# Attention with one more step between the turn of the probabilities and their value product, four homes for the turned probabilities, and ScalarE's copies of a step issued ahead of its exponents

**Profile.** The page is one execution under the profiler, slowest core; times in us unless marked ns, Lnnn a source line. Parts: engine busy times, 40 slices in busy tenths (PEclk is TensorE's granted clock), DMA queues, the critical chain, the costliest instruction groups (busy, mean ns, idle before and its releaser), DMA issues.

```text
span 2757.7 us, 48181 instructions
## 1 busy us (share of the span) xinstructions
PE 2591.9 (94%) x19513; PEld 2464.0 (89%) x19513; DVE 1230.9 (45%) x2123; ACT 924.4 (34%) x1680; POOL 67.3 (2%) x199
## 2 busy tenths in 40 slices
PE   6999999998898899999999999999888988999998
PEld 6999998986587789999989999989756977999998
DVE  4444325345736554442254442253456555444323
ACT  4222223224633532222232222232345435322221
POOL 1000000001100000000000000000111000000000
PEclk9999999999988999999999999999999989999999
DMA  6232323331023122333223233233311321232321
GB/s 179 85 91 84 99 84 94 117 122 32 18 91 100 30 71 84 91 89 95 71 67 91 84 93 89 78 102 117 106 33 39 92 77 31 84 90 85 98 84 64
DMA packets 383971, 229.80 MB, mean 83 GB/s; under 512 B 6636, under 2 KB 371198, under 8 KB 383840
## 3 DMA queue, kind: packets, MB, share of 16 engines
q1 hardware_dynamic: 378272, 206.59, 25.5%
q0 software_dynamic: 4368, 16.92, 1.8%
q10 hardware_dynamic: 1200, 4.46, 0.4%
HBM read 214.39 MB, written 18.79 MB: 85 GB/s over the span
## 4 chain that ended last, share of the span: by engine, by line
PE 84%; DVE 8%; ACT 4%; issue 2%; DMA 1%; DVEq 0%; SPq 0%; ACTq 0%
PE psum L625 71%; PE psum L846 4%; PE psum L681 3%; PE psum L600 3%; DVE w_lo L1343 2%; PE psum L865 2%; DVE x L1381 1%; PE psum L867 1%; ACT w_hi L1029 1%; PE psum L640 1%; ACT probs_t L1029 1%; DVE u_lo L1338 1%; DVE probs L1529 1%; DVE y_mix L1378 1%; DMA w_raw<-in_w_ffn_gu 0%
## 5 line engine op out<-in xcount | busy, mean ns | idle before, releaser
L625 PE MATMUL psum<-u_hi,w_hi 128*128 128x272 f32 x3840 | 817.3, 292 | 26.6 <-DVE w_lo L1343 14.2
L625 PE MATMUL psum<-u_lo,w_hi 128*128 128x272 f32 x3840 | 808.3, 289 | 0.0
L625 PE MATMUL psum<-u_hi,w_lo 128*128 128x272 f32 x3840 | 807.9, 289 | 0.0
L1029 ACT ACTIVATE w_hi<-w_raw 128x1024 fp32r<-128x1024 f32 (+1 forms) x336 | 376.6, 1121 | 1138.5 <-PE psum L625 1056.1
L625 PEld LDWEIGHTS psum<-u_hi,w_hi 128*128 128x128 f32 x3840 | 611.1, 190 | 31.1 <-DVE w_lo L1343 16.8
L625 PEld LDWEIGHTS psum<-u_lo,w_hi 128*128 128x128 f32 x3840 | 613.4, 190 | 0.0
L625 PEld LDWEIGHTS psum<-u_hi,w_lo 128*128 128x128 f32 x3840 | 609.1, 190 | 0.0
L1343 DVE TENSOR_TENSOR w_lo<-w_raw,w_hi 128x1024 fp32r<-128x1024 f32 (+1 forms) x336 | 436.4, 1299 | 361.4 <-ACT w_hi L1029 360.6
L625 PE MATMUL psum<-h_hi,w_hi 128*128 128x272 f32 x1408 | 307.6, 290 | 0.4
L625 PE MATMUL psum<-h_lo,w_hi 128*128 128x272 f32 x1408 | 304.7, 287 | 0.0
L625 PE MATMUL psum<-h_hi,w_lo 128*128 128x272 f32 x1408 | 304.6, 287 | 0.0
(11 more groups left out here) (205 smaller groups left out, 2370.1 us busy)
## 6 DMA issues: line engine op xcount, KB each, us to landing
w_raw<-in_w_ffn_gu SPq DMA_DIRECT2D x176, 512.0 KB, 3.8
w_raw<-in_w_ffn_dn SPq DMA_DIRECT2D x64, 704.0 KB, 4.6
w_raw<-in_w_in SPq DMA_DIRECT2D x48, 512.0 KB, 3.8
w_raw<-in_w_out SPq DMA_DIRECT2D x16, 512.0 KB, 4.1
w_raw<-in_w_ckv SPq DMA_DIRECT2D x16, 512.0 KB, 4.1
bias_tab_dram<-bias_rev_dram POOLq DMA_DIRECT2D x1, 5120.0 KB, 22.4
table<-bias_tab_dram SPq DMA_DIRECT2D x16, 320.0 KB, 3.0
out<-k_nat POOLq DMA_DIRECT2D x4, 1024.0 KB, 5.0
```

The lines of the kernel that those rows point to most:

```text
L625: pe_last[0] = pe.matmul(psum[:, bank + part, 0:c1 - c0], w, xx[:, c0:c1], start=s0, stop=s1)
L1029: return act.activation(out, src, ACT.Copy, scale=scale)
```

**Timings so far.**

| what | value |
|---|---|
| median of three runs | 2759.39 us |
| the profiled execution: its own time | 2759.49 us |
| the profiled execution: its span | 2757.7 us |
| TensorE matmuls busy | 2591.9 us (94%) |
| VectorE busy | 1230.9 us (45%) |
| ScalarE busy | 924.4 us (34%) |
| TensorE in the chain that ended last | 84% of the span |
| turned copy `probs_t` on ScalarE in that chain | 1% |
| value products (L846) in that chain | 4% |

**Computes.**

```python
# A, per head, own keys up to the query's chunk, learned bias
s = jnp.einsum('bcqhd,bckhd->bchqk', qc, kb).astype(jnp.float32) * DHA ** -0.5 + bias
p = jax.nn.softmax(s, axis=-1)
o = jnp.einsum('bchqk,bckhd->bcqhd', p.astype(vb.dtype), vb)
...
# B, per head: two maps, distance penalty, difference, then a norm per head
s = s - slopes[:, None, None] * dist
p = jax.nn.softmax(s, axis=-1)
a = p[:, 0] - lam * p[:, 1]
return jnp.einsum('bhqk,bkhe->bqhe', a.astype(v.dtype), v)
...
# C
s = jnp.einsum('bthd,bmhd->bhtm', q, mem_k).astype(jnp.float32) * DHC ** -0.5
p = jax.nn.softmax(s, axis=-1)
return jnp.einsum('bhtm,bmhd->bthd', p.astype(mem_v.dtype), mem_v)
```

**Change tried.** The value product of a unit moves from one step after its turn to two steps after. The turned probabilities have four places in place of two; the two new ones are the tiles `sumsq` and `sumx`, of which the attention makes no other use. In ScalarE's list for a step, the copies of turned probabilities move from behind the exponents to ahead of them, and the high half of an output tile (`out_high`) from ahead of them to behind. The turns keep their step, their two PSUM banks and their number; no instruction is added or taken away.

```diff
 LAG = 3
+VALUE_LAG = 5
...
         turn_at = [t + LAG for t in range(len(units))]
+        value_at = [t + VALUE_LAG for t in range(len(units))]
         steps = []
-        for t in range(turn_at[-1] + 3):
+        for t in range(value_at[-1] + 2):
...
-                if turn_at[last] + 2 == t:
+                if value_at[last] + 1 == t:
...
-                "value": [u for at_, u in zip(turn_at, units) if at_ + 1 == t],
-                "valued": [u for at_, u in zip(turn_at, units) if at_ + 2 == t],
+                "value": [u for at_, u in zip(value_at, units) if at_ == t],
+                "valued": [u for at_, u in zip(value_at, units) if at_ + 1 == t],
...
+    def turned_home(u):
+        n_ = u["unit"] % 4
+        return probs_t[:, n_, :] if n_ < 2 else (sumsq, sumx)[n_ - 2][:, :]
...
                         mm = pe.matmul(psum[0:rows, 6 + ub, 0:128],
-                                       probs_t[0:keys, ub, k * rows:(k + 1) * rows], v,
+                                       turned_home(u)[0:keys, k * rows:(k + 1) * rows], v,
                                        start=k == 0, stop=k == tiles - 1)
...
         def attention(l, steps):
             for step in steps:
+                for u in step["turn"]:
+                    ub, rows, n = u["unit"] % 2, rows_of(u["i"]), keys_of(u)
+                    act.wait_ge(turned, l * TOTAL["unit"] + u["unit"] + 1)
+                    if u["unit"] >= 4:
+                        act.wait_ge(values_done, l * TOTAL["unit"] + u["unit"] - 3)
+                    home = turned_home(u)
+                    full = n // 128 * rows
+                    copy(home[:, 0:full], psum[:, 4 + ub, 0:full]).then_inc(turned_kept, 1)
+                    if n % 128:
+                        copy(home[0:n % 128, full:full + rows], psum[0:n % 128, 4 + ub, full:full + rows]
+                             ).then_inc(turned_kept, 1)
                 for it in step["uses"]:
-                    if it["use"] == "out" and it["tile"] < 4:
-                        out_high(l, it)
...
-                for u in step["turn"]:
-                    ub, rows, n = u["unit"] % 2, rows_of(u["i"]), keys_of(u)
-                    act.wait_ge(turned, l * TOTAL["unit"] + u["unit"] + 1)
-                    if u["unit"] >= 2:
-                        act.wait_ge(values_done, l * TOTAL["unit"] + u["unit"] - 1)
-                    full = n // 128 * rows
-                    copy(probs_t[:, ub, 0:full], psum[:, 4 + ub, 0:full]).then_inc(turned_kept, 1)
-                    if n % 128:
-                        copy(probs_t[0:n % 128, ub, full:full + rows], psum[0:n % 128, 4 + ub, full:full + rows]
-                             ).then_inc(turned_kept, 1)
+                for it in step["uses"]:
+                    if it["use"] == "out" and it["tile"] < 4:
+                        out_high(l, it)
```

**Forecast.** The prediction took ScalarE's order to hold TensorE, the fullest engine, in the attentions. Recovered idle time of 9 us in A, 3 in B and 1 in C, 13 a layer, about 27 in all, gave 2732 us, range 2717 to 2747.

**Effect.** The kernel now needs 1.2% less time.

The changed kernel took 2725.84 us (median of 4 runs, 2720.93 to 2730.10) beside 2760.17 us for the kernel before (4 runs, 2757.33 to 2761.19): a ratio of 0.9875, with a 95% interval of 0.9858 to 0.9892, or 34.3 us less.

A forecast was written before the change was run, and what follows sets the result against it.

The forecast's parts named there:

- A: First attention of each layer: about 13% of 83 us idle on TensorE, 11 us, of which 9 us a layer come back.
- B: Second attention of each layer: 12% of 50 us idle on TensorE, 6 us; half counted, 3 us a layer back.
- C: Third attention of each layer: 6% of 18 us idle on TensorE, 1 us, all of it coming back.
- this chain: In the attentions, score, bias, exponent and copy follow within one TensorE round; copy waits 31.1 us (matmuls), 41.3 us (weight loads).
- ramps: Each attention's start and end, where idle time of TensorE was expected to stay; no separate size given.
- Nothing is added to any engine: Whole kernel: the change was said to add nothing to any engine; no time given.
- The way to the other side: Late exponents delay combination and turn some 0.5 us in each of 40 B units: about 2772 us; slower given 0.04.

**Why the prediction was right, and where its sizes were off.**

**The main cause.** A, B and C are the three attentions, each run once in both layers. TensorE's value products waited for ScalarE's copies of turned probabilities, because in ScalarE's list each copy stood behind the exponents of the newest scores. These waits were 31.1 us by the matmuls and 41.3 us by the weight loads of the kernel (two views of the same waits), and after the change there are none; the kernel went from 2760.17 to 2725.84 us. With only ScalarE's order changed they fell to 0.6 and 4.9 us, and the kernel took 2731.78 us, 26.5 less than the 2758.31 us of the kernel before beside it. That moved the exponents of the step from ahead of the copy to behind it, and nothing else but the high halves of four output tiles of A and four of C in each layer. These high halves aren't the cause: with the extra step and the homes alone they stood in their old place, and the kernel took 36.8 us less. The prediction had named this chain: a score, a bias, an exponent and a copy in one round of TensorE's list. The trace before shows the copy held back: the turn that it copies was done at 649.66 us, and in the chain of waits the copy follows the exponent's readout (650.70, 0.18 us) at 650.88. The Trainium skill says on its page "PSUM — Partial Sum Buffer" (Engine vs sequencer instructions) that the queues of ScalarE, VectorE and GpSimd are strictly first in, first out; by that rule a copy can't pass the exponent, and the trace agrees with that copy.

**That the waits were not for a place to write.** The rival reading is that two homes were too few. With four homes alone the kernel took 2758.97 us (ratio 1.0008), and 72.3 us of waits were still there, beside 72.4 before. The Trainium skill's page "Perfetto Trace Analysis" (Optimization Strategy) says that one and the same gap repeated on the fullest engine can mean that buffers are too few. Here the gap repeated in each head of A (15 waits in 8 heads of a layer), and it was the order of a queue.

**Total: 27 us predicted, 34.3 measured.** The time of 2725.84 us lies in the range of 2717 to 2747 and 6 us under the 2732 that was forecast. (9 us of A, 3 of B and 1 of C are 13 us in a layer and 26 in two; the prediction wrote 27.) The two profiled executions differ by 30.2 us and their attentions by 30.7, so some 4 us of the 34.3 are in no stage. The term that was mis-sized is A. The prediction put 11 us of idle time a layer on it and let 9 come back; by the stages it gave 12.8 and 12.0, some 1 us of the 12.8 by a longer stretch at the lower clock before (granted clock 0.97 in that stage, 0.98 in the other three). The idle time before was more than was taken: between 617 and 703 us TensorE was busy 72.75 of 86.00 us, so 13.25 idle, where 13% of 83 us had been counted. The value products' waits for copies were 11.0 us a layer of it. Nearly all came back, since the same stage after is full:

```profile
621.00:694.10 73.10, 72.17 (x464) 50.66 (x462) 41.65 (x164) 42.84 (x132) 11.48 (x44) 1.00 0.14 44
```

That leaves 0.93 us idle. To hold back 2 us of A for ramps was wrong, because nothing there but the copies held TensorE up for long.

**C: counted too short, and it gave nothing.** The prediction took C as 18 us with 6% idle and let 1 us a layer come back. From its first score to its last value product C takes 31.8 us, with 2.8 us idle, 1.8 of them for copies. These waits went, and yet C took 31.9 and 32.0 us after: its scores now waited twice for an exponent, by 0.48 us, which with the extra step and ScalarE's old order they did not (31.0 and 30.4 us). What took the rest is open.

**B: the size held, the reason did not.** The prediction gave B half of its idle time, 3 us a layer, on the ground that copies come free while turns (transposes of the probabilities) still wait for VectorE's combination. It measured 4.0 and 2.3 us, and the 1.7 us between them are a stretch of layer 1 at the lower clock (granted 0.54 from 2050.8 to 2054.5 us). But with the copies freed by ScalarE's order alone, B got only 0.9 us shorter (a late head from 13.4 to 13.1 us). The value products' waits for copies were 2.7 us of B's 7.7 us idle, both in its first 9 us, where the last products of A fall too; in the later heads it was the turns that waited. The extra step brought a late head to 12.0 us, and one step further took it back to 13.1 us (13.5 in one of four). So in B the extra step doesn't act by more slack, which the later step has too. It sets other value products ahead of the turns that wait. Ahead of the turn of the sample rows stand 8 matmuls in place of 4, and that wait went from 0.54 to 0.11 us; with 2 matmuls it was 0.76 us. A second turn, of the block with 256 keys, waited 0.68 us and then not at all. Together that is 1.11 us, and the head became 1.10 us shorter, so the waits account for it. That the number of matmuls ahead sets them is argued from these three cases; no run changed it by itself.

**"Nothing is added to any engine."** True of the work, not of the waits. The way to the other side that the prediction named, exponents coming late in B behind copies that wait for turns, is there in small: with the extra step and homes but ScalarE's old order, B took 51.0 us in each layer, and with the new order 52.2 and 53.9, the same in the profile of a second run. Of this 1.2 us a layer is the order: between the first two heads of B a turn waited 1.34 us for its combination, with the old order 0.38. The other 1.7 us is the lower clock. Over the six stages the old order is 4.5 us shorter in the traces (335.5 against 340.0). By the times the two can't be told apart: 2721.49 us with a ratio of 0.9872 (0.9855 to 0.9888) on one chip, 2725.84 us with 0.9875 (0.9858 to 0.9892) in the other comparison. What can be said is that the extra step with its homes has the whole gain, and that the new order on top of it brings none that shows.

**What to carry to other kernels.**

When the fullest engine waits for a short copy, look at what stands ahead of that copy in its own engine's list. An instruction that depends on old data and feeds the fullest engine belongs ahead of one that waits for the newest, or its use belongs a step later; either may do, and the two are not to be added up. A step of lag also changes which long and short pieces fall together in a cycle, so try the next lags too and read them stage by stage, because one stage may give back what another gains.

**What the runs showed that I had not expected.**

The order of work repeats almost exactly: timed by the exponents of their sample rows, the distances of the heads of A in the changed kernel were 7.27, 8.78, 9.96, 9.61, 10.39, 9.21 and 9.96 us in layer 0 and 7.26, 8.78, 9.96, 9.61, 10.39, 9.22 and 9.95 in layer 1. One distance does not repeat from layer to layer: from the first B head to the second it was 14.43 us in layer 0 and 16.10 in layer 1, and the second run of the same kernel had 14.42 and 16.10. It was 12.97 and 12.96 with ScalarE's old order. The layers differ there by the clock. In both, TensorE first waits 1.34 us for a combination, until 707.23 us in layer 0 and 2050.22 in layer 1. In layer 0 the granted clock stays at 1.00 behind it; in layer 1 it is 0.54 from 2050.8 to 2054.5 us, and four score matmuls of 128x384 took 2.77 us in place of 1.46. Why the clock fell in one layer and not in the other stays open.
